# The order of value products and transposes within an attention step

## The edit

Within a step the value products of unit S-3 are issued before the transposes of unit S-2 and not after them. All operations, operands, buffers and semaphore counts stay as they were.

```diff
@@ -569,12 +569,12 @@
                     scores(s, S)
                 if S == 2:
                     pe.wait_ge(v_free, NT)
-                if 0 <= S - 2 < ALL_UNITS:
-                    transposes((S - 2) % ATT_UNITS, S - 2)
                 if S >= 3:
                     if s == 3:
                         pe.wait_ge(vg_ready, g + 1)
                     mix_values((S - 3) % ATT_UNITS, S - 3)
+                if 0 <= S - 2 < ALL_UNITS:
+                    transposes((S - 2) % ATT_UNITS, S - 2)
                 if g < A_KV - 1 or g == A_KV - 1 and s < 2 * K0_STEPS:
                     block_step(g, s)
```

## What the kernel has to compute

```python
def _sink_alibi_attention(qb, kb, vb, key_ok, sinks):
    s = jnp.einsum('bnikgd,bnjkd->bnkgij', qb, kb).astype(jnp.float32) * (A_HEAD_DIM ** -0.5)
    ...
    s = s - slopes[:, :, None, None] * dist
    ...
    p = jax.nn.softmax(jnp.concatenate([s, sk], axis=-1), axis=-1)[..., :-1]
    o = jnp.einsum('bnkgij,bnjkd->bnikgd', p.astype(vb.dtype), vb)
    return o
```

## Where the time went without the edit

| | before |
|---|---|
| median of three runs | 1535.1 us (1535.05 to 1538.31) |
| the profiled execution, its own time | 1536.87 us |
| its span in the profile | 1535.0 us |
| TensorE (PE) busy | 1505.5 us, 98% |
| TensorE weight loads (PEld) busy | 1418.6 us, 92% |
| VectorE (DVE) busy | 846.2 us, 55% |
| ScalarE (ACT) busy | 454.7 us, 30% |
| GpSimd (POOL) busy | 517.3 us, 34% |
| chain of waits, share on PE | 93% |
| granted TensorE clock, mean | 0.995 |

### One profiled run, no edit

The page is one execution under the profiler, slowest core; times in us unless marked ns, Lnnn a source line. Parts: engine busy times, 40 slices in busy tenths (PEclk is TensorE's granted clock), DMA queues, the critical chain, the costliest instruction groups (busy, mean ns, idle before and its releaser), DMA issues.

```text
span 1535.0 us, 24191 instructions
## 1 busy us (share of the span) xinstructions
PE 1505.5 (98%) x9622; PEld 1418.6 (92%) x9622; DVE 846.2 (55%) x1411; ACT 454.7 (30%) x808; POOL 517.3 (34%) x466
## 2 busy tenths in 40 slices
PE   7999999999989999999999999999999999999997
PEld 7998878887779999999999999999999999999996
DVE  6115767777874633646257111377686776784113
ACT  5112333343453132131142000215335152461002
POOL 5142111111102321223224323335454453545433
PEclk9999999999999999999999999999999999999998
DMA  5221010100001111111101333111111111122223
GB/s 202 79 63 58 18 42 28 45 29 29 15 20 37 42 45 35 32 34 41 45 35 57 114 100 100 65 48 56 56 54 57 42 56 50 51 83 85 85 84 117
DMA packets 29350, 89.39 MB, mean 58 GB/s; under 512 B 3600, under 2 KB 8784, under 8 KB 29264
## 3 DMA queue, kind: packets, MB, share of 16 engines
q1 hardware_dynamic: 19632, 64.27, 12.8%
q10 hardware_dynamic: 9632, 23.91, 4.8%
HBM read 76.64 MB, written 11.67 MB: 58 GB/s over the span
## 4 chain that ended last, share of the span: by engine, by line
PE 93%; DVE 4%; issue 1%; DMA 1%; ACT 1%; ACTq 0%; POOL 0%; DVEq 0%; POOLq 0%
PE ps L386 60%; PE ps L551 10%; PE ps L431 8%; PE ps L491 2%; PE ps L507 2%; PE ps L520 2%; PE ps L715 1%; PE ps L636 1%; PE ps L620 1%; PE ps L631 1%; PE ps L610 1%; DVE arena L1293 1%; PE ps L530 1%; DVE Yr L1402 1%; DVE arena L1265 1%
## 5 line engine op out<-in xcount | busy, mean ns | idle before, releaser
L386 PE MATMUL ps<-H,w_hi 128*128 128x364 f32 x2796 | 566.8, 330 | 10.1 <-ACT H L825 7.7
L351 POOL CAST w_hi<-raw 128x512 fp32r<-128x512 f32 x226 | 185.6, 821 | 974.1 <-PE ps L386 594.6
L386 PEld LDWEIGHTS ps<-H,w_hi 128*128 128x128 f32 x2796 | 479.1, 189 | 12.5 <-issue 11.0
L386 PE MATMUL ps<-H,w_lo 128*128 128x364 f32 x1716 | 379.2, 329 | 0.0
L353 POOL TENSOR_TENSOR w_lo<-raw,w_hi 128x512 fp32r<-128x512 f32 x226 | 324.2, 1435 | 18.1
L386 PEld LDWEIGHTS ps<-H,w_lo 128*128 128x128 f32 x1716 | 299.6, 189 | 0.0
L551 PE MATMUL ps<-H,w_hi 128*128 128x364 f32 x672 | 145.0, 338 | 1.0 <-DVE arena L1238 1.0
L386 PE MATMUL ps<-Yr,w_hi 128*128 128x364 f32 x636 | 141.2, 330 | 0.9 <-DVE Yr L1590 0.9
L916 ACT ACTIVATE arena<-arena,sm 128x256 f32<-128x256 f32 (+1 forms) x144 | 69.6, 485 | 211.0 <-DVE sm L1278 211.0
L431 PE MATMUL ps<-w_hi,H 128*128 128x256 f32 (+1 forms) x720 | 129.8, 282 | 1.3 <-ACT Y L875 0.7
L1539 DVE TENSOR_TENSOR arena<-ps,arena 128x1092 f32 (+1 forms) x15 | 19.4, 1295 | 197.8 <-PE ps L386 197.8
(11 more groups left out here) (199 smaller groups left out, 1813.9 us busy)
## 6 DMA issues: line engine op xcount, KB each, us to landing
raw<-weights SPq DMA_DIRECT2D x113, 512.0 KB, 3.5
arena<-xT ACTq DMA_DIRECT2D x15, 546.0 KB, 5.3
x_scratch<-arena ACTq DMA_DIRECT2D x8, 546.0 KB, 6.0
arena<-x_scratch ACTq DMA_DIRECT2D x8, 546.0 KB, 3.7
arena<-k_scratch ACTq DMA_DIRECT2D x8, 304.0 KB, 4.1
yT<-arena SPq DMA_DIRECT2D x2, 768.0 KB, 4.4
yT<-arena SPq DMA_DIRECT2D x2, 576.0 KB, 3.2
k_scratch<-Y ACTq DMA_DIRECT2D x2, 512.0 KB, 2.8
```

The source lines that it names most:

```text
L351: pool.tensor_copy(w_hi[:, s, cols], raw[:, s, cols]).then_inc(w_hi_done, 1)
L386: mm = pe.matmul(sets[st][:, c, 0:CW], lw[:, s, w], rx[:, k, c * CW:(c + 1) * CW], start=(first and n == 0 and m == 0), stop=(last and n = ...
```

## Timing with the edit

The edit hardly moved the run time (-0.18%).

The kernel with the value products ahead of the transposes takes 1533.72 us (median of 12 runs, 1531.94 to 1537.06) against 1536.75 us before (12 runs, 1534.85 to 1539.84). The ratio is 0.9982, with a 95% interval of 0.9973 to 0.999: about 3 us faster, a small gain but clear of noise. The profiled executions have spans of 1535.0 us before and 1531.8 us after.

A forecast was written before the change was run, and what follows sets the result against it. TensorE, busy for 98% of the span, was taken to bound the kernel. Terms 3.3 + 1.0 + 2.1 + 1.8 + 0.6 + 0.5 - 2.3 = +7.0 us, cut to 5 us, gave 1540 us, range 1535.3 to 1545.

The forecast's parts named there:

- The change adds and removes no instruction ... Only waits can change.: In the attention steps on TensorE: the same instructions in another order, so only waits differ; no term for busy time.
- The new waits for ScalarE's copy: Value products, moved forward, wait for ScalarE's copy of the transposed probabilities, which stands behind the exponentials; 0.29 us per last-group step.
- Behind the gates' tanh: Steps where ScalarE's tanh stands before the copy: products wait 0.36 us, six times, 2.1 us.
- in the last group before its end: About eleven full steps of the last group: 3.3 us of waits, about 1 us more where a key drain delays VectorE.
- the long wait near the end: At the 1.6 us wait for VectorE, transposes would stand behind products waiting for ScalarE's copy: 0.6 us more.
- Emptying the pipeline: At the attention's end the last transposes lose their cover: some 0.5 us more.
- Waits of 0.6 us where VectorE drains the queries at the start of three groups: A query drain at the start of three groups costs 0.6 us each, 1.8 us slower.
- The gain of 2.3 us from covering the transposes' short waits for VectorE: Seven short waits for VectorE's probabilities, 2.7 us together, mostly vanish behind 0.6 us of value products: 2.3 us faster.
- The sum: All estimated waits added and the covered waits subtracted: +7.0 us, slower.
- A discount to 5 us: Of the +7.0 us only 5 us was taken, as stalled steps let VectorE and ScalarE catch up.
- The strongest way to the other side: Copies come in time and products fill nearly the whole 4.3 us transposes' wait: 1531 us; chance of faster 0.09.

## Looking back

### Why the prediction was wrong

The prediction was 1540 us, slower by 5 us than the 1535.1 us that three runs had given; measured was a gain of 3 us, 1533.72 against 1536.75 us (ratio 0.9982, 0.9973 to 0.999).

**The main cause of the outcome.** One change of the array's shape fewer per attention step makes TensorE busy for 11.1 us less (1505.5 to 1494.4 us); new waits of 7.9 us take most of that back. With ScalarE's copy moved ahead of its exponentials, so that it delays neither order, the new order alone was worth 11.5 us (1525.86 against 1537.41 us), or 10 us between executions of the same granted clock. With the products brought to the full 128\*128 shape of their neighbours in the old order, a step fell from 5.00 to 4.66 us, twice 0.17 us.

**The step that failed: "The change adds and removes no instruction ... Only waits can change."** The price of an instruction was taken to be independent of its neighbours. The trace of before showed otherwise, in rows that the prediction did not count: the weight loads idle for 0.17 us ahead of the products and 0.17 us ahead of the projection, marked "issue", 9.7 and 9.4 us in all, and none between loads of one shape. The matrix instructions are drawn as busy over these gaps, so 98% busy looked like 98% work. The ledger of shapes, 64\*128, 128\*128, 128\*64, 128\*128 per step before, and two neighbours of 128\*128 after, gives one gap fewer for some 60 steps: about 11 us.

**The new waits for ScalarE's copy: right in place, and roughly in size.** They grew from 1.2 to 10.8 us. Behind the gates' tanh they were forecast at 2.1 us and are 2.9 us (six waits of 0.44 to 0.52 us). They were forecast at 4.3 us in the last group before its end, and the trace has 3.7 us from its third step to 422 us. At the long wait near the end, 1.6 us for VectorE before, 2.2 us was forecast and 2.3 us, for the copy, is there. Emptying the pipeline was forecast at 0.5 us more and took 0.3 us more (0.95 + 0.52 against 0.52 + 0.65 us).

**Waits of 0.6 us where VectorE drains the queries at the start of three groups, 1.8 us: mostly wrong.** At the start of the second and third group no such wait stands; at that of the last one there is one of 0.46 us.

**The gain of 2.3 us from covering the transposes' short waits for VectorE: it came, and was given back.** The seven short waits (2.7 us) are gone. But in five of those places the products, now first, wait 0.4 us each for VectorE to empty their PSUM bank, and in a sixth they stand for 0.6 us with no releaser named: 2.6 us that nothing in the sum stood for.

**The sum.** The waits were forecast at +7.0 us and came to +7.9 us (9.6 us more for the copy, 2.6 us for the bank and the unnamed one, 4.3 us less for the transposes). That these two agree is in part luck: the drains that did not come and the cover that was given back err in opposite ways. A discount to 5 us, "since a stalled step gives VectorE and ScalarE time to catch up", was wrong. The range of 1535.3 to 1545 us missed since a term of -11 us was not in it at all. The strongest way to the other side, 1531 us with the copies in time and the VectorE wait covered, named the right side for the wrong reason: the copies were late, that cover could give 4.3 us at most, and the order alone gave about 10 us.

### What to carry to other kernels

List the array shape (rows\*columns) of each matrix instruction in a TensorE loop, and count its changes: here each one between 128\*128 and 128\*64 costs 0.17 to 0.18 us, shown as idle weight loads with the releaser "issue" while the matrix engine looks busy. Order independent work so that instructions of one shape stand together, and then see whether the operand of what moved forward is there in time: here waits of 9.6 us more for a copy that stood behind the exponentials in ScalarE's order took most of the 11 us back, and moving the copy up brought the kernel from 1533.72 to 1525.86 us (6.4 us between spans at the same clock, 1532.9 to 1526.5 us at 0.994). Moving the work back instead has its own price, when another engine begins its step with the result: the products at the end of the step saved the same change of shape and made the kernel 3 us slower (ratio 1.0019 to before).

### What the runs showed of the hardware

Between 128\*128 and 128\*64 the weight loads stand still for 0.17 us. Into the 64\*128 shape the gap is 0.23 us and out of it 0.33 us; how much of these two is the change of shape was not measured on its own.

At the end of the attention, where TensorE waits up to 2.3 us at a time, every one of these kernels has a stretch at a granted clock of 1.2 GHz. In the kernel before it runs from 433.7 to 437.1 us and begins 1.0 us behind the end of a wait of 1.58 us. With the products in full shape it runs from 418.6 to 422.0 us and begins at the end of the same wait of 1.58 us. With the new order and the copy first, the fall comes during a wait of 1.78 us and the stretch is twice as long, 422.2 to 429.0 us. With the products in full shape a second one follows at 428.7 us, after waits of 0.81, 0.60 and 0.63 us; the kernel before has waits of 0.52, 0.65 and 0.64 us in the same place and stays at 2.4 GHz. What decides this was not isolated.
